# A hybrid decoder step: the order of exponentials, weight halves and value-page loads in the block attention

## What was changed

It runs the nine exponentials of a unit in two groups, five in the quarter 13 of the unit and four in quarter 14. It writes the high weight half at the end of the last quarter of a slot and no longer ahead of the third, and the low half at the start of the second quarter of the next slot and no longer in the fourth. The second half of the value pages of the last six chunks `Q` is issued by SyncE, on semaphores of its own. The store of the value rows moves from ahead of chunk 18 to ahead of chunk 31.

```diff
-    TAIL, CHUNKS = 14, 5
+    TAIL, CHUNKS, SHARED = 14, 5, 26
...
+    def landed(self, kind, Q, bi):
+
+        c = 2 * Q + bi
+        if kind == "v" and bi and Q >= self.SHARED:
+            return self.s[f"v_late{Q % 2}"], 64 * ((Q - self.SHARED) // 2 + 1)
+        n = c // 4 + 1
+        return (self.k_in if kind == "k" else self.v_in)[c % 4], 64 * n
...
     def sync(self, sp):
...
+            for Q in range(self.SHARED, 32):
+                if qr == self.BASE0 + 3 * Q + 14:
+                    self.page(sp, "v", Q, 1, (s["v_used"], Q - 1))
...
     def pool(self, pool):
...
-            if Q == 18:
+            if Q == 31:
                 self.out_of(pool, ("rows", self.order.index(23), 0))
                 pool.dma_start(d["v_prompt_o"]...
...
-            for bi in range(2):
+            for bi in range(2 if Q < self.SHARED else 1):
                 self.page(pool, "v", Q, bi, (s["v_used"], Q - 1) if Q >= 2 else None)
...
-    def exps(self, act, U):
+    def exps(self, act, U, blocks):
...
-        for k in (NBLK, *range(NBLK)):
+        for k in blocks:
...
         @block.scalar
...
-                    if qi == 2:
-                        e.high(act, m + j + AHEAD)
...
                     for U in b.rel(qr, 13):
-                        b.exps(act, U)
+                        b.exps(act, U, (NBLK, 0, 1, 2, 3))
+                    for U in b.rel(qr, 14):
+                        b.exps(act, U, (4, 5, 6, 7))
                     if qi == 1 and j > 24:
                         b.gate_scalar(act, j - 25)
+                    if qi == 3:
+                        e.high(act, m + j + AHEAD)
...
         @block.vector
...
                             b.evacuate(dve, j - 1)
+                    if qi == 1 and j:
+                        e.low(dve, m + j - 1 + AHEAD)
...
                     if qi == 3:
-                        e.low(dve, m + j + AHEAD)
                         if j > 24:
...
                 if j == 0:
+                    e.low(dve, m + n - 1 + AHEAD)
                     b.evacuate(dve, n - 1)
```

More of the change, by code:

```diff
@@ L2056 @@
             "turned", "turn_out", "scores", "own_scores", "biased", "own_biased", "biases", "exped", "recips", "v_used", "o_ready", "o_rows",
-            "p_scores", "p_biased", "p_max", "p_exped", "p_recip", "p_probs", "g_hi", "g_lo", "gs_gated", "swish"]
+            "p_scores", "p_biased", "p_max", "p_exped", "p_recip", "p_probs", "g_hi", "g_lo", "gs_gated", "swish", "v_late0", "v_late1"]
     BASE0, PERIOD = 40, 12
     SC, TN, MI, PR = 2, (3, 4, 5), 6, 7
-    TAIL, CHUNKS = 14, 5
+    TAIL, CHUNKS, SHARED = 14, 5, 26
     def __init__(self, e, p_in, p_out, res_in, res):
@@ L2166, in page @@
         src = e.d[f"cache_{kind}"][0].rearrange("n t h c -> n t (h c)")
-        dst, sem = (self.kring, self.k_in) if kind == "k" else (self.vring, self.v_in)
+        dst, sem = self.kring if kind == "k" else self.vring, self.landed(kind, Q, bi)[0]
         for g in range(4):
@@ L2171, in page @@
                 eng.wait_ge(*free)
-            eng.dma_start(dst[c % 4][:, g:g + 1, :], src[ds(page, 1), :, 256 * hp:256 * hp + 256].rearrange("n t c -> t n c")).then_inc(sem[c % 4], 16)
+            eng.dma_start(dst[c % 4][:, g:g + 1, :], src[ds(page, 1), :, 256 * hp:256 * hp + 256].rearrange("n t c -> t n c")).then_inc(sem, 16)
     def sync(self, sp):
@@ L2245, in tensor @@
             c = 2 * Q + bi
-            pe.wait_ge(self.k_in[c % 4], 64 * (c // 4 + 1))
+            pe.wait_ge(*self.landed("k", Q, bi))
             for hi in range(2):
@@ L2288, in tensor @@
                 for bi in range(2):
-                    c = 2 * Q + bi
-                    pe.wait_ge(self.v_in[c % 4], 64 * (c // 4 + 1))
+                    pe.wait_ge(*self.landed("v", Q, bi))
                 for g in range(4):
```

## The program it belongs to

```python
def _moba_sample(q, k_new, v_new, k_pool, v_pool, page_table, slopes):
    k_past = k_pool[page_table].reshape(db, PAST_LEN, KV_HEADS, HEAD_DIM)
    ...
    kmean = jnp.mean(kb.astype(jnp.float32), axis=3)           # 8 blocks of 256 keys
    gate = jnp.einsum('bkgqd,bknd->bkgqn', qg, kmean)
    gval, gidx = lax.top_k(gate, ksel)                         # the best 3 blocks
    k_sel = kb[bi, ki, gidx]
    v_sel = v_pool[phys, :, ki[..., None], :]
    ...
    o = _moba_attend(qg, k_own, v_own, bias_own, k_sel, v_sel, bias_sel)   # softmax(q k + bias) v
```

## The kernel as it stood

| | before |
|---|---|
| median of 3 runs (lowest to highest) | 2142.26 us (2141.7 to 2146.09) |
| the profiled execution: its own time, its span | 2143.32 us, 2141.7 us |
| mean granted TensorE clock | 0.984 |
| busy: TensorE matmul, VectorE, ScalarE, GpSimd | 96%, 54%, 44%, 10% |
| value products of the attention, first to last | 1514.6 to 1855.6 us |
| TensorE busy in 1500 to 1850 us, in stretches of 50 us | 48.0, 49.1, 48.8, 47.9, 47.0, 48.7, 46.0 us |

### Its profile

The page is one execution under the profiler, slowest core; times in us unless marked ns, Lnnn a source line. Parts: engine busy times, 40 slices in busy tenths (PEclk is TensorE's granted clock), DMA queues, the critical chain, the costliest instruction groups (busy, mean ns, idle before and its releaser), DMA issues. The chain is left out here.

```text
span 2141.7 us, 40252 instructions
## 1 busy us (share of the span) xinstructions
PE 2056.6 (96%) x15826; PEld 1946.7 (91%) x15826; DVE 1158.8 (54%) x1840; ACT 940.3 (44%) x1533; POOL 222.0 (10%) x386
## 2 busy tenths in 40 slices
PE   6999999999999999999999999899999999899996
PEld 6899999999999999999999997798888878799976
DVE  5647766556465565466545544635554555545445
ACT  6545445334244342345433344425554555433442
POOL 1000000010100101000100000010233334200000
PEclk9999999999999999999999999999999999999998
DMA  8486555564655646655555574586788877655741
GB/s 239 130 243 165 150 140 133 136 171 124 172 143 148 172 124 163 194 146 147 149 147 152 145 235 138 163 236 179 216 256 256 263 237 223 213 143 157 223 151 50
DMA packets 537229, 373.29 MB, mean 174 GB/s; under 512 B 14907, under 2 KB 506616, under 8 KB 536170
## 3 DMA queue, kind: packets, MB, share of 16 engines
q1 hardware_dynamic: 516210, 303.38, 51.2%
q0 software_dynamic: 20832, 67.34, 10.0%
HBM read 349.48 MB, written 21.19 MB: 173 GB/s over the span
## 5 line engine op out<-in xcount | busy, mean ns | idle before, releaser
L123 ACT ACTIVATE w_high<-w_raw 128x2048 fp32r<-128x2048 f32 x232 | 443.4, 1911 | 663.5 <-PE bank L172 605.0
L128 DVE TENSOR_TENSOR w_low<-w_raw,w_high 128x2048 fp32r<-128x2048 f32 x232 | 531.3, 2290 | 300.6 <-ACT w_high L123 300.5
L167 PE MATMUL bank<-x_hi,w_high 128*128 128x320 f32 x1664 | 496.2, 313 | 0.0
L167 PE MATMUL bank<-x_lo,w_high 128*128 128x320 f32 x1664 | 490.6, 310 | 0.0
L167 PEld LDWEIGHTS bank<-x_hi,w_high 128*128 128x128 f32 x1664 | 313.3, 188 | 1.1
L167 PEld LDWEIGHTS bank<-x_lo,w_high 128*128 128x128 f32 x1664 | 313.4, 188 | 0.2
L172 PE MATMUL bank<-x_hi,w_low 128*128 128x320 f32 x1664 | 260.9, 309 | 0.0
L172 PEld LDWEIGHTS bank<-x_hi,w_low 128*128 128x128 f32 x1664 | 248.3, 188 | 0.0
L167 PE MATMUL bank<-xo_x_hi,w_high 128*128 128x320 f32 x640 | 206.9, 334 | 8.4 <-PEq L105 8.4
L167 PE MATMUL bank<-xo_x_lo,w_high 128*128 128x320 f32 x640 | 197.4, 319 | 0.0
L2172 POOL DMA_DIRECT2D value_pages<-in_cache_v x256 | 137.8, 538 | 222.1 <-issue 148.4
(11 more groups left out here) (429 smaller groups left out, 3474.1 us busy)
## 6 DMA issues: line engine op xcount, KB each, us to landing
w_raw<-in_ev_w_in SPq DMA_DIRECT2D x104, 1024.0 KB, 5.8
w_raw<-in_od_w_in SPq DMA_DIRECT2D x40, 1024.0 KB, 6.5
w_raw<-in_ev_w_out SPq DMA_DIRECT2D x32, 1024.0 KB, 6.0
value_pages<-in_cache_v POOLq DMA_DIRECT2D x256, 128.0 KB, 3.3
key_pages<-in_cache_k SPq DMA_DIRECT2D x256, 128.0 KB, 3.0
w_raw<-in_ca_w_kv SPq DMA_DIRECT2D x16, 1024.0 KB, 6.9
w_raw<-in_ca_w_q SPq DMA_DIRECT2D x16, 1024.0 KB, 5.8
w_raw<-in_od_w_out SPq DMA_DIRECT2D x16, 1024.0 KB, 5.9
```

The lines of the kernel that those rows point to most:

```text
L123: self.nc.scalar.activation(self.w_high[n % HI][:], self.w_raw[n % RAW][:], ACT.Copy).then_inc(self.w_hi, 1)
L128: self.nc.vector.tensor_tensor(self.w_low[n % RAW][:], self.w_raw[n % RAW][:], self.w_high[n % HI][:].bitcast(F32), ALU.subtract).then_inc ...
L167: e.nc.tensor.matmul(out, hi[:, k, cols], rhs(k)[part], start=(k == 0 and part == 0), stop=False)
```

## A guess before measuring

The prediction took TensorE to bound the block attention; removable waits of 10.9 + 4.5 + 1.2 = 16.6 us at most, taken as 13 us after new short waits, gave 2142.3 - 13 = 2129.3 us, range 2123.5 to 2138.

## Measured

Faster: a run takes 1.0% less time than it did.

The changed kernel takes 2121.32 us (median of 4 runs, 2118.76 to 2123.10) against 2142.45 us before (median of 4 runs): 21.1 us less, ratio 0.9897, 95% interval 0.9880 to 0.9914. The profiled execution took 2122.2 us, its span is 2120.4 us, against 2141.7 us.

A forecast was written before the change was run, and what follows sets the result against it.

The forecast's parts named there:

- TensorE bounds the attention, and only its waits can go: Block attention: TensorE has matmuls in flight 47 to 49 of every 50 us, all arithmetic stays, only its waiting time can go.
- the sum: TensorE's waits in the stretch read: 10.9 us for m_q, 4.5 us for value pages, 1.2 us for past_keys, 16.6 us at most.
- The six waits for the copy into m_q, 10.9 us, end: Key transposes: ScalarE's m_q copy comes 3.9 us earlier; the longest wait was 2.9 us, so all six go.
- 1.8 us had been forecast: ScalarE's key copies into past_keys: about 1.8 us earlier, behind only four exponentials, so TensorE's 1.2 us wait may go.
- The waits for value pages, 4.5 us, end: Value products, last 60 us: GpSimd issue-bound; with half of the last twelve page sets on another queue, both waits vanish.
- Some 3.6 us of the 16.6 us would be lost to VectorE's later subtraction: VectorE's later subtraction: new short waits take some of the 16.6 us at most, leaving a gain of 13 us.
- The way to the other side: a later low half ahead of the scores stalls VectorE, 2149 us: VectorE: later half delays scores and bank evacuations 0.5 us in each of 40 slots, TensorE stalls 20 us; slower: chance 0.04.

## Afterwards

### Why the prediction missed: right way, too small

The forecast was 2129.3 us with 2123.5 us as the lowest likely time; measured were 2121.32 us, 21.1 us below the kernel before where 13 us had been forecast. The main cause of the gain: TensorE, which had stood still while ScalarE wrote a 1.90 us weight half ahead of two copies that TensorE needed, and while value pages came late, now runs through, and its clock no longer falls behind those waits. Moving the weight halves alone took 11.7 us off (2142.69 to 2130.99 us); moving page loads and a store alone took 4.3 us off (2142.69 to 2138.37 us). In the attention's stretch TensorE's idle time fell by 17 us and its busy time by 5 us.

**TensorE bounds the attention, and only its waits can go.** This step failed. It is right for the waits, but matmul time was taken as fixed, and it was not: in the attention it fell by 5.0 us with the same matmuls. Three of the waits (2.10, 2.87, 3.44 us) were each followed by 3.4 us at half the clock, 1.7 us of lost work each. This is the term that the sum lacked. It could have been read before: of the eight stretches of 50 us from 1450 to 1850 us the granted clock was 0.97 in the three that held this half clock and 1.00 in the others. The forecast's reading of 47 to 49 us of busy time in every 50 us also left out the last of them, with 46.0. With waits of 17.4 us put back into the changed kernel, by filling work on ScalarE ahead of the same copies, its time rose by 29.8 us and the busy time of its matmuls from 1480 us on by 10.1 us, so the clock answers to the waits.

**The six waits for the copy into m_q, 10.9 us, end.** Right in effect, but half of its reason did nothing. The waits were TensorE's for ScalarE to copy a PSUM bank out into m_q. The forecast had four exponentials (2.0 us) and the weight half (1.9 us) leave the way of the copy, 3.9 us in all; the copy near 1500 us did come 3.3 us earlier, as soon as its bank was full. But TensorE's transposes take three banks in turn and a key step fills four, so it waits for the m_q copy at the third and for the first key copy (into past_keys) at the fourth. Splitting the exponentials alone left the time at 2142.95 us against 2142.69 us: the four exponentials that left the way of the m_q copy then stood ahead of the first key copy as before, and there were 10.1 us of waits for key copies. Moving the weight halves alone gave 2130.99 us, against 2129.96 us for halves and exponentials together. What counts is which work stands ahead of each copy in ScalarE's order, and the weight half is what left the way of both.

ScalarE in the changed kernel, where the weight half now follows the key copies (the first of them 1.3 us earlier than before, where 1.8 us had been forecast):

```profile
1496.31 0.39 ACT L2393 ACTIVATE m_q<-bank 128x256 f32<-128x256 f32 x1 [1.33 <-PE bank L2341]
...
1498.56 2.03 ACT L2368 ACTIVATE past_keys<-bank 128x512 f32<-128x512 f32 x4
1500.47 1.93 ACT L123 ACTIVATE w_high<-w_raw 128x2048 fp32r<-128x2048 f32 x1
```

**The waits for value pages, 4.5 us, end.** Right. Half of the last page loads on SyncE, with the later store, gave 4.3 us alone; added to the new order of exponentials and weight halves they gave 8.6 us (2129.96 to 2121.32 us). The reason is GpSimd's issue rate. Before, it put out one page each 1.16 us:

```profile
1811.83 0.54 POOL L2172 DMA_DIRECT2D value_pages<-in_cache_v  x1 [0.62 <-issue]
1812.98 0.54 POOL L2172 DMA_DIRECT2D value_pages<-in_cache_v  x1 [0.61 <-issue]
1814.13 0.54 POOL L2172 DMA_DIRECT2D value_pages<-in_cache_v  x1 [0.62 <-issue]
```

Eight pages of a chunk thus take 9.2 us. In the last chunks the changed kernel's value products come faster than that, 6.6 to 8.3 us apart:

```profile
1803.73 1.08 PE L2304 MATMUL bank<-value_pages,ms_pt 128*32 128x128 f32 x32
1812.01 1.08 PE L2304 MATMUL bank<-value_pages,ms_pt 128*32 128x128 f32 x32
1818.63 1.08 PE L2304 MATMUL bank<-value_pages,ms_pt 128*32 128x128 f32 x32
1825.83 1.08 PE L2304 MATMUL bank<-value_pages,ms_pt 128*32 128x128 f32 x32 [0.20 <-DMA value_pages<-in_cache_v]
1832.76 1.08 PE L2304 MATMUL bank<-value_pages,ms_pt 128*32 128x128 f32 x32
```

Before, the same products lay 6.8 to 10.1 us apart, 8.5 us on average, so GpSimd was already a little behind. A faster TensorE waits more for a GpSimd that must issue all pages: with the order alone the page waits were 7.5 us, in an execution 7 us slower than the median, and with the weight halves alone 5.2 us. By the medians the two parts alone give 12.7 and 4.3 us, 17.0 in all, and together 21.1 us. By the ratios the surplus is 3.4 us, and the widths of the three intervals put an estimated 5.5 us to either side of it, so the times do not show that the parts are worth more together. With SyncE's share in place, the store of the value rows had no part: put back alone it left the kernel at 2121.15 us.

**Some 3.6 us of the 16.6 us would be lost to VectorE's later subtraction.** This deduction was wrong, and it is the second step that failed. The later low half did cost one wait, 0.7 us, as VectorE subtracts ahead of gathering the queries:

```profile
1491.15 2.28 DVE L128 TENSOR_TENSOR w_low<-w_raw,w_high 128x2048 fp32r<-128x2048 f32 x1
1493.35 0.37 DVE L2504 COPY ms_q<-m_q 128x64 f32<-128x64 f32 x2
```

The wait for VectorE's last low part of the attention's output grew by 0.6 us besides (3.8 to 4.4 us). Against that, a wait of 0.5 us at the value products and 0.6 us at the key rows went, which the sum had not named. From 1480 us on TensorE's idle time fell by 16.1 us, and the named waits account for it: 16.6 + 0.5 + 0.6 us gone and 0.2 + 0.7 + 0.6 us left or new come to 16.2 us.

**The way to the other side: a later low half ahead of the scores stalls VectorE, 2149 us.** It did not come. VectorE's waits for high halves, 19.8 us in six waits at the attention's end before, were 5.8 us in four in the changed kernel's last stretch, and they shrank in the attention as a whole. Before, from 1440 to 1870 us:

```profile
DVE w_low L128 <- ACT w_high L123: 45.3, 14, 6.9
```

After, in the same stretch:

```profile
DVE w_low L128 <- ACT w_high L123: 10.8, 7, 2.3
```

The later halves alone do this: between 1440 and 1860 us the waits were 43.0 us before, 5.2 us with only the halves moved and 27.3 us with only the exponentials split. Near 1500 us VectorE had stood for 3.65 us until the high half was written; in the changed kernel that half ends at 1502.40 us and the low half starts at 1504.48 us, behind other work.

So the sum fell short by two terms: 5.2 us of clock that it lacked, and 3.1 of the 3.6 us that it took off for new waits. Those came to about 1.3 us, and 1.1 us of small waits ended in return. Together that is the 8.3 us between the 13 us forecast and the 21.3 us of the two profiled spans.

### What to carry to other kernels

Where one engine copies out the banks of another, ask of every long instruction in its order which copies stand behind it; work that has a tile of slack goes behind all of them, and moving only something that slides in ahead of the next copy buys nothing (exponentials alone: 1.0002; weight halves alone: 0.9941). Read the granted clock beside each wait of TensorE: 17.4 us of waits put back cost 29.8 us, some 10 us of it as slower matmuls. Before making the bounding engine faster, compare the pace of what feeds it: 9.2 us for eight page issues was partly hidden when the products came 8.5 us apart, and less so at 6.6 to 8.3 us. Without the page loads moved, the kernel stayed at 2129.96 us in place of 2121.32 us.

### What the runs showed of the hardware

The clock fell after waits of TensorE that seem short beside the whole. At the place near 1500 us it fell to half after a wait of 2.10 us before, after one of 2.09 us with the pages alone changed, and after one of 1.73 us with the exponentials alone split. Yet before, a wait of 2.06 us near 1684 us was followed by no fall, and with waits put back one of 1.72 us near 1498 us by none. The clock takes only two values in these traces; the Trainium skill ("TensorE: Matmul & The Clock Gate", What's actually happening) states the same two, 1.2 and 2.4 GHz, and the granted clock of 0.50 and 1.00 agrees. After the fall the half clock held on while TensorE was already fully busy: 6 us at 0.50 in the kernel with the new order alone, and 6 us at 0.50 with waits put back.

Value pages issued by SyncE on the queue of the 1 MB weight loads landed in 3.7 us (median of 24), against 3.9 us for the 24 that GpSimd issued in the same stretch (1780 to 1840 us) and 3.6 us for GpSimd's over the whole kernel. No delay from sharing that queue shows in these medians.
